# Who issues the down weights of a routed expert stage: SyncE behind the up weights, or ScalarE from its own DMA queue

## The chip, the cores and the metric

The kernel runs on one core of a Trainium2 chip, as one launch. The metric is device time in microseconds (us), the median of several executions. A time difference in the text is always against the kernel before. SP is SyncE, which here only issues DMA transfers; ACT is ScalarE, PE is TensorE, DVE is VectorE and POOL is GpSimd.

## The reference, cut to what matters

The program is a hybrid block (a gated delta rule and an mLSTM branch, then a hierarchical mixture of experts) followed by two layers of a second block. The change is in the mixture of experts:

```
for grp in range(N_GROUPS):
    sl = slice(grp * EXPERTS_PER_GROUP, (grp + 1) * EXPERTS_PER_GROUP)
    hg = jnp.einsum("td,edf->tef", ht, w_gate[sl].astype(jnp.float32))
    hu = jnp.einsum("td,edf->tef", ht, w_up[sl].astype(jnp.float32))
    act = jax.nn.silu(hg) * hu * combine[:, sl, None]
    y = y + jnp.einsum("tef,efd->td", act, w_down[sl].astype(jnp.float32))
```

There are 512 tokens of width 1024, 32 experts of inner width 256, and each token goes to 2 experts. All is float32. The gate, up and down weights of one expert are 1 MB each (1024 KB), 96 MB in all.

## The kernel before

Tokens are sorted by expert. A slot is a pair of blocks of 64 rows, each with one expert. There are 24 slots (`MOE_SLOTS`), in an order in which two main slots (experts known when the program is built: 16 main slots for the 32 experts) are followed by one overflow slot (experts chosen at run time for blocks beyond the first 64 rows; most are empty). So slots 2, 5, 8, ... 23 are overflow slots, the others main.

Each engine runs its own loop over the slots, tied by semaphores. On PE, slot s is: `up(s)` (32 matmuls, line 1734: gate and up of both experts), `turn(s+1)` (8 transposes of the next rows, line 1723), `down(s-1)` (16 matmuls, line 1757), `turn_act(s)` (2 transposes, line 1744). The other PE names follow from this: `down(s)` comes only after `up(s+1)`. ACT does the Silu of a slot (line 1792) and then `rows_out(s-1)`, two copies of the down results out of PSUM (line 1786), which POOL scatters to memory.

Weights lie in two buffers for even and odd slots. `UP[s % 2]` takes four transfers of 1024 KB for a main slot (`up_load`, line 1650, four transfers: gate and up of two experts); `DOWN[s % 2]` takes two (`down_load`, line 1654): for even slots a part of W, for odd slots HN. A buffer is free when PE has read it: `up_load(s+2)` waits for `moe_up >= s+1` (end of `up(s)`), `down_load(s+1)` for `moe_down >= 2*s` (end of `down(s-1)`). SP issues both, for all main slots, in the order of its loop, in the queue that the profile calls q1. POOL issues the weights of the overflow slots, the gathers of rows and the scatters, in q0. ACT's queue is q10; before, the stage uses it only at its end, for the four reads of the results (line 1800).

The memory transfers of one queue are served in the order of issue. PE needs `up_load(s+2)` at the start of `up(s+2)`, and `down_load(s+1)` at the start of `down(s+1)`, which PE reaches only after `up(s+2)`.

Of the kernel before, what the change touches and what calls it, by code (L numbers as in the profile page):

```python
# [53 lines left out]
MOE_SLOTS = (NE + OVERFLOW) // 2  # L54
# [57 lines left out]
def build(nc, a, hn_rows, idx_rows, y_rows, out):  # L112
    with ExitStack() as ctx:
# [3 lines left out]
        def sem(name):  # L117
            return ctx.enter_context(nc.semaphore(name))
# [95 lines left out]
        moe_act, moe_add, moe_down = sem("moe_act"), sem("moe_add"), sem("moe_down")  # L214
# [1413 lines left out]
        def down_tile(s, x):  # L1628
            return DOWN[s % 2][:, 2048 * x:2048 * x + 2048]

        def is_main(s):
            return ORDER[s] < NE // 2
# [5 lines left out]
        def expert_rows(name, e):  # L1638
            return a[name][0, e].rearrange("(p k) n -> p (k n)", p=P)
# [8 lines left out]
        def up_load(sp, s, x):  # L1648
            for j, name in enumerate(("w_gate", "w_up")):
                sp.dma_start(up_tile(s, x, j), expert_rows(name, 2 * ORDER[s] + x)).then_inc(u_loaded[s % 2], 16)  # L1650

        def down_load(sp, s):
            for x in range(2):
                sp.dma_start(down_tile(s, x), expert_rows("w_down", 2 * ORDER[s] + x)).then_inc(d_loaded[s % 2], 16)

        def moe_sp(sp):
            for x in range(2):
                sp.wait_ge(*block1_after(MOE_AT + x - RING))
                up_load(sp, 0, x)
            sp.wait_ge(*block1_after(MOE_AT + 2 - RING))  # L1660
            down_load(sp, 0)
            up_load(sp, 1, 0)
            sp.wait_ge(hnt_done, 2 * NT)
            down_load(sp, 1)
            sp.wait_ge(hn_out, 16)
            up_load(sp, 1, 1)
            for s in range(MOE_SLOTS - 1):
                if s + 2 < MOE_SLOTS and is_main(s + 2):
                    sp.wait_ge(moe_up, s + 1)
                    for x in range(2):  # L1670
                        up_load(sp, s + 2, x)
                if s >= 1 and is_main(s + 1):
                    sp.wait_ge(moe_down, 2 * s)
                    down_load(sp, s + 1)
            sp.wait_ge(moe_up, MOE_SLOTS - 1)
            sp.wait_ge(moe_down, 2 * (MOE_SLOTS - 1))

# [102 lines left out]
        def moe_act_(act):  # L1780
            def rows_out(s):
                if s >= 2:
                    act.wait_ge(y_written[s % 2], 16 * (s // 2))
                for hf in range(2):
                    act.wait_ge(moe_down, 2 * s + hf + 1)
                    act.activation(YB[:, s % 2, hf * 512:(hf + 1) * 512], PS[6 + hf][:, :], ACT.Copy).then_inc(moe_yb, 1)

            for s in range(MOE_SLOTS):
                act.wait_ge(moe_up, s + 1)
                if s >= 2:  # L1790
                    act.wait_ge(moe_act, s - 1)
                act.activation(SG[:, s % 2, :], PS[2 + s % 2][:, 0:DE], ACT.Silu).then_inc(moe_sg, 1)  # L1792
                if s >= 1:
                    rows_out(s - 1)
            rows_out(MOE_SLOTS - 1)
            for j in range(2):
                act.wait_ge(y_written[j], 8 * MOE_SLOTS)
            by_token = y_rows[0:2 * S, :].rearrange("(k t p) d -> p t k d", k=2, t=NT)
            for t in range(NT):
                act.dma_start(YG[:, t, :, :], by_token[:, t, :, :]).then_inc(y_gathered[t], 16)  # L1800
# [923 lines left out]
        def block1_after(n):  # L2724
            if n in (B1 + 17, B1 + 18):
                return gd_intra, 8
            return (ada_part, 1) if n == ADA_DVE else (ada_acc, n + 1) if n < ADA_FIRST else (proj_done, BLOCK1_END[n - B1] + 1)
# [46 lines left out]
        @block.sync  # L2774
        def _(sp):
            for n in range(MID_AT + 1):
                if n == 1:
                    sp.wait_ge(pack1_in, N_PACK1)
                    sp.dma_start(X[:, :, :], a["x"].rearrange("b (t p) d -> p (b t) d", p=P)).then_inc(x_in, 16)
                load(sp, n, None, block1_parts(n), block1_after(n - RING) if n >= RING else None)  # L2780
            mid_load(sp)
            merge_sp(sp)
            moe_sp(sp)
            with sp.Fori(0, LAYERS) as L:
                for j in range(12, 12 + L_BLOCKS):
                    load(sp, LB + j, None, layer_parts(L, j), layer_after(L, j))
                for u in range(UNITS_D):
                    unit_load(sp, L, u)
            sp.wait_ge(h_ready, KC + 2 * NT)
            sp.dma_start(out.rearrange("b (t p) d -> p (b t) d", p=P), OUTB[:, :, :]).then_inc(out_written, 16)  # L2790
            sp.wait_ge(out_written, 16)
# [81 lines left out]
        def _(act):  # L2873
# [26 lines left out]
            router_act(act, own)  # L2900
            rope_tables_act(act)
            moe_act_(act)
            act.wait_ge(moe_add, KC)
            norm_act(act, own, 2)
# [91 lines left out]
```

## Time and profile before

| what | value |
|---|---|
| median of 3 runs | 3081.83 us (3080.43 to 3085.6) |
| the profiled execution's own time | 3077.33 us |
| its span | 3075.3 us |
| PE busy | 2858.7 us, 93% of the span |
| ACT busy | 606.9 us, 20% |
| q1 (SP's queue) | 285.23 MB, 26.1% of 16 engines' span |
| q10 (ACT's queue) | 5.39 MB, 0.5% |
| the expert stage | about 956 to 1271 us of the span |

A row of a window gives, for each engine, its busy time in that stretch and how many instructions it ran, then the granted TensorE clock as a share of full speed (1.00 is 2.4 GHz, 0.50 is 1.2 GHz), the mean busy share of the sixteen DMA engines and what they moved in GB/s. A row of a timeline gives start, duration, engine, line, operation, and in square brackets how long the engine had been idle and what ended it.

### The profile page before, as it was taken

What the parts mean: (1) busy time and instruction counts of PE and PEld (TensorE: products, weight loads), DVE (VectorE), ACT (ScalarE), POOL (GpSimd) and SP (SyncE); (2) the same over time, 40 slices, a digit from 0 to 9 for tenths busy, and PEclk for the clock granted to TensorE, in tenths of its full rate; (3) what the DMA queues carried; (4) which work ended last, traced back from release to release, by engine and by line L of the source; (5) the groups of instructions that cost most, each with busy time, mean ns of one, the idle gap of its engine ahead of it and who ended that gap; (6) DMA issues with size and microseconds to landing.
All of it is one profiled execution on the core that took longest, in us unless ns stands there. A gap on an engine that the chain in (4) does not pass through costs nothing.

```text
span 3075.3 us, 31589 instructions
## 1 busy us (share of the span) xinstructions
PE 2858.7 (93%) x12055; PEld 1698.0 (55%) x12055; DVE 1326.4 (43%) x1975; ACT 606.9 (20%) x1216; POOL 578.2 (19%) x439
## 2 busy tenths in 40 slices
PE   6999967969997999689999999999999999999998
PEld 4444442744544333234554468888545554588887
DVE  3355549367732111223411167771223212477741
ACT  2132230310111111132313022210122221222211
POOL 1000002321001233200000125453200000154451
PEclk8989978989997999899999999999999999999999
DMA  6110005169825999602101222222221111222221
GB/s 243 56 54 28 1 1 191 58 230 320 298 112 214 390 388 364 236 31 82 55 28 60 78 82 83 83 76 76 74 82 55 42 68 55 82 83 83 66 93 48
DMA packets 174721, 365.04 MB, mean 119 GB/s; under 512 B 16429, under 2 KB 96843, under 8 KB 160967
## 3 DMA queue, kind: packets, MB, share of 16 engines
q1 hardware_dynamic: 144032, 285.23, 26.1%
q0 software_dynamic: 28928, 72.41, 6.6%
q10 hardware_dynamic: 1613, 5.39, 0.5%
q8 instruction: 99, 1.62, 0.2%
q14 instruction: 49, 0.39, 0.0%
HBM read 403.49 MB, written 16.78 MB: 137 GB/s over the span
## 4 chain that ended last, share of the span: by engine, by line
PE 82%; DVE 8%; DMA 6%; issue 2%; ACT 2%; POOL 1%; ACTq 0%; SPq 0%; DVEq 0%; POOLq 0%
PE PSALL L526 33%; PE PSALL L2473 24%; PE PSALL L1734 5%; PE PSALL L1757 2%; DMA AR<-in_w_ada 2%; PE PSALL L467 2%; DMA W<-in_ada_w 2%; PE PSALL L2042 1%; PE PSALL L833 1%; PE PSALL L814 1%; PE PSALL L1206 1%; DVE TMP L505 1%; DVE AR L339 1%; PE PSALL L1723 1%; PE PSALL L431 1%
## 5 line engine op out<-in xcount | busy, mean ns | idle before, releaser
L526 PE MATMUL PSALL<-HN,W 128*128 128x512 f32 x1440 | 663.0, 612 | 8.6 <-DVE HN L508 7.7
L526 PEld LDWEIGHTS PSALL<-HN,W 128*128 128x128 f32 x1440 | 273.4, 196 | 353.0 <-issue 333.7
L526 PE MATMUL PSALL<-AR,W 128*128 128x512 f32 x752 | 327.6, 593 | 1.8 <-ACT AR L2341 1.8
L2473 PE MATMUL PSALL<-AR,W 128*128 128x256 f32 x1376 | 313.8, 379 | 4.9 <-DVE AR L2641 4.9
L2473 PEld LDWEIGHTS PSALL<-AR,W 128*128 128x128 f32 x1376 | 261.3, 190 | 41.1 <-issue 5.6
L526 PEld LDWEIGHTS PSALL<-AR,W 128*128 128x128 f32 x752 | 142.5, 190 | 181.2 <-issue 181.2
L2433 POOL TENSOR_TENSOR AR<-W 128x512 f32<-128x512 f32 x22 | 28.2, 1280 | 1004.9 <-DMA W<-in_w_up 794.1
L2473 PE MATMUL PSALL<-HN,W 128*128 128x256 f32 x672 | 158.7, 379 | 0.0
L526 PE MATMUL PSALL<-W,HN 128*128 128x512 f32 x320 | 142.1, 602 | 4.4 <-DVE W L1164 4.4
L2473 PEld LDWEIGHTS PSALL<-HN,W 128*128 128x128 f32 x672 | 127.7, 190 | 18.2 <-issue 1.0
L2473 PE MATMUL PSALL<-AR 128*128 128x256 f32 x528 | 118.9, 379 | 0.0
L2628 DVE TENSOR_SCALAR AR<-AR,VEC 128x512 f32<-128x512 f32 x88 | 111.4, 1266 | 5.3 <-ACT AR L2564 3.8
L2473 PEld LDWEIGHTS PSALL<-AR 128*128 128x128 f32 x528 | 100.3, 190 | 13.6
L526 PEld LDWEIGHTS PSALL<-W,HN 128*128 128x128 f32 x320 | 61.7, 194 | 81.8 <-issue 77.3
L2629 DVE SCALAR_TENSOR_TENSOR AR<-AR,VEC 128x512 f32<-128x512 f32 x88 | 99.9, 1136 | 3.1
L2630 DVE SCALAR_TENSOR_TENSOR AR<-AR,VEC 128x512 f32<-128x512 f32 x88 | 99.9, 1135 | 3.1
L2438 POOL TENSOR_TENSOR W<-W 128x512 f32<-128x512 f32 (+1 forms) x50 | 101.1, 2022 | 0.0
L1734 PE MATMUL PSALL<-AR 128*64 128x512 f32 x384 | 89.5, 621 | 7.5 <-DMA AR<-in_w_up,AR 3.7
L1734 PE MATMUL PSALL<-W,AR 128*64 128x512 f32 x384 | 87.6, 610 | 3.6 <-DMA W<-in_w_up,AR 2.2
L1812 DVE TENSOR_TENSOR AR<-PSALL,AR 128x256 f32<-128x256 f32 x24 | 10.2, 425 | 187.0 <-ACT AR L1792 187.0
L624 DVE TENSOR_TENSOR H<-H,TMP 128x512 f32<-128x512 f32 x24 | 18.7, 784 | 141.5 <-ACT TMP L609 141.3
L2473 PE MATMUL PSALL<-AR,HN 128*128 128x256 f32 x352 | 78.6, 379 | 0.0
(545 smaller groups left out, 3858.8 us busy)
## 6 DMA issues: line engine op xcount, KB each, us to landing
W<-in_w_up SPq DMA_DIRECT2D x60, 1024.0 KB
W<-in_w_in SPq DMA_DIRECT2D x24, 2048.0 KB
AR<-in_w_ada POOLq DMA_DIRECT2D x24, 2048.0 KB, 9.0
W<-in_w_down SPq DMA_DIRECT2D x16, 1408.0 KB
W<-in_ada_w SPq DMA_DIRECT2D x32, 512.0 KB, 5.6
W<-in_w_gate SPq DMA_DIRECT2D x16, 1024.0 KB
W<-in_w_down SPq DMA_DIRECT2D x16, 1024.0 KB
AR<-in_w_gate SPq DMA_DIRECT2D x16, 1024.0 KB
```

The costliest lines, as they stand in the source:

```text
L339: ins = dve.scalar_tensor_tensor(acc, w[:, k, :], c[:, k:k + 1], acc, ALU.mult, ALU.add)
L431: mm = pe.matmul(PS[4 + i % 2][32 * g:32 * g + 32, :], CACT[:, 0, k:k + 1].to_broadcast([P, 32]), MID[:, q, k % 2, :], start=(k < 4), stop ...
L467: pe.matmul(PS[6][:, :], ones, squares[:, c % 2, :], start=(c == 0), stop=(c in (NEXT_EARLY - 1, KC - 1)), skip_group_check=True).then_inc ...
L505: own(dve.scalar_tensor_tensor(TMP[:, c % 2, :], H[:, c, :], GAIN[:, j, c:c + 1], RSTD[:, :], ALU.mult, ALU.mult))
L526: mm = pe.matmul(o, l, r, start=(i == 0), stop=(i == len(products) - 1))
L1734: mm = pe.matmul(PS[2 + s % 2][r, :].rearrange("p (j n) -> p j n", j=2), XT[:, s % 2, k, r], up_cols(s, x, k), start=(k == 0), stop=(k == ...
L1757: mm = pe.matmul(PS[6 + hf][r, :], ACTT[:, s % 2, k, r], w[:, k, hf * 512:(hf + 1) * 512], start=(k == 0), stop=(k == 1))
L2438: pool.tensor_tensor(s3, a[0][0], a[1][0], ALU.subtract).then_inc(done, 1)
L2473: mm = pe.matmul(o, w[:, j, :], moving[:, j, :], start=(fresh and j == 0), stop=(j == n - 1), skip_group_check=True)
L2628: own(dve.tensor_scalar(acc, src[:, 0:S], conv_col(0, FT * x + p), None, ALU.mult))
L2629: own(dve.scalar_tensor_tensor(acc, src[:, 1:S + 1], conv_col(1, FT * x + p), acc, ALU.mult, ALU.add))
L2630: dve.scalar_tensor_tensor(acc, src[:, 2:S + 2], conv_col(2, FT * x + p), acc, ALU.mult, ALU.add).then_inc(ff_conv, 1)
```

## The change

`down_load(s+1)` for main slots with s >= 1 is no longer issued by SP but by ACT, right behind the two copies of `rows_out(s-1)`. It keeps its data, size and buffer. ACT has by then waited for `moe_down >= 2*s`, which is what SP waited for. The first two down loads (slots 0 and 1) stay on SP. The other 14 pairs move.

```
@@ moe_sp
                     sp.wait_ge(moe_up, s + 1)
                     for x in range(2):
                         up_load(sp, s + 2, x)
-                if s >= 1 and is_main(s + 1):
-                    sp.wait_ge(moe_down, 2 * s)
-                    down_load(sp, s + 1)
             sp.wait_ge(moe_up, MOE_SLOTS - 1)
             sp.wait_ge(moe_down, 2 * (MOE_SLOTS - 1))
@@ moe_act_
                 if s >= 1:
                     rows_out(s - 1)
+                    if s + 1 < MOE_SLOTS and is_main(s + 1):
+                        down_load(act, s + 1)
             rows_out(MOE_SLOTS - 1)
```

On SP, in the steady part of the stage, the program before has, from the up load of slot 4 (W) over the down loads of slots 3 (HN) and 4 (W), the up loads of slots 6 (W) and 7 (AR) to the down load of slot 6 (W):

```order
L1650 DMA W<-in_w_gate 128x2048
L1650 DMA W<-in_w_up 128x2048
L1654 DMA HN<-in_w_down 128x2048 x2
L1654 DMA W<-in_w_down 128x2048 x2
L1650 DMA W<-in_w_gate 128x2048
L1650 DMA W<-in_w_up 128x2048
L1650 DMA W<-in_w_gate 128x2048
L1650 DMA W<-in_w_up 128x2048
L1650 DMA AR<-in_w_gate 128x2048
L1650 DMA AR<-in_w_up 128x2048
L1650 DMA AR<-in_w_gate 128x2048
L1650 DMA AR<-in_w_up 128x2048
L1654 DMA W<-in_w_down 128x2048 x2
```

The changed program has at the same place on SP (second half of slot 4's up load, then slots 6 and 7):

```order
L1650 DMA W<-in_w_gate 128x2048
L1650 DMA W<-in_w_up 128x2048
L1650 DMA W<-in_w_gate 128x2048
L1650 DMA W<-in_w_up 128x2048
L1650 DMA W<-in_w_gate 128x2048
L1650 DMA W<-in_w_up 128x2048
L1650 DMA AR<-in_w_gate 128x2048
L1650 DMA AR<-in_w_up 128x2048
L1650 DMA AR<-in_w_gate 128x2048
L1650 DMA AR<-in_w_up 128x2048
```

The rows of line 1654 are gone; the up loads now stand behind each other alone. On ACT, in the first slots, the changed program has (1789 is the Silu, 1783 the copies; these were lines 1792 and 1786 before, with nothing between them):

```order
L1783 ACTIVATE AR<-PSALL 128x512 x2
L1654 DMA HN<-in_w_down 128x2048 x2
L1789 ACTIVATE AR<-PSALL 128x256
L1783 ACTIVATE AR<-PSALL 128x512 x2
L1654 DMA W<-in_w_down 128x2048 x2
L1789 ACTIVATE AR<-PSALL 128x256
L1783 ACTIVATE AR<-PSALL 128x512 x2
L1789 ACTIVATE AR<-PSALL 128x256
```

Each main slot's two down transfers now stand between the copies of one slot and the Silu of the next, and so in queue q10. The lines of functions behind `moe_sp` have numbers smaller by three in the changed kernel, and by one behind the insertion in `moe_act_`.

## Rows read from the trace of the kernel before

**Rows 1.** Page, the chain of waits: shares of the span by engine and line
```profile
PE 82%; DVE 8%; DMA 6%; issue 2%; ACT 2%; POOL 1%; ACTq 0%; SPq 0%; DVEq 0%; POOLq 0%
PE PSALL L526 33%; PE PSALL L2473 24%; PE PSALL L1734 5%; PE PSALL L1757 2%; DMA AR<-in_w_ada 2%; PE PSALL L467 2%; DMA W<-in_ada_w 2%; PE PSALL L2042 1%; PE PSALL L833 1%; PE PSALL L814 1%; PE PSALL L1206 1%; DVE TMP L505 1%; DVE AR L339 1%; PE PSALL L1723 1%; PE PSALL L431 1%
```

**Rows 2.** Windows of the expert stage: its start, then one period of three slots
```profile
956.00:1035.10 79.10, 63.53 (x282) 24.99 (x282) 11.88 (x22) 6.70 (x13) 22.84 (x23) 0.89 0.80 323
1081.40:1117.80 36.40, 36.40 (x175) 13.68 (x176) 6.41 (x12) 4.76 (x10) 12.06 (x12) 1.00 1.00 385
```

**Rows 3.** Timeline of PE: up of slots 2 to 5 and 7, then down(6)
```profile
990.42 7.09 PE L1734 MATMUL PSALL<-W,AR 128*64 128x512 f32 x32 [2.16 <-DMA W<-in_w_up,AR]
...
1005.39 8.78 PE L1734 MATMUL PSALL<-AR 128*64 128x512 f32 x32 [2.77 <-DMA AR<-in_w_up]
...
1019.21 7.09 PE L1734 MATMUL PSALL<-W,AR 128*64 128x512 f32 x32
...
1035.13 9.85 PE L1734 MATMUL PSALL<-AR 128*64 128x512 f32 x32 [3.72 <-DMA AR<-in_w_up,AR]
...
1062.14 7.09 PE L1734 MATMUL PSALL<-AR 128*64 128x512 f32 x32
...
1070.25 3.65 PE L1757 MATMUL PSALL<-W,AR 128*64 128x512 f32 x16
```

**Rows 4.** Timeline of SP: issues from the up load of slot 7 on
```profile
1045.02 0.33 SPq L1650 DMA_DIRECT2D AR<-in_w_gate  x1
...
1046.34 0.72 SPq L1650 DMA_DIRECT2D AR<-in_w_up  x1
1049.69 0.80 SPq L1654 DMA_DIRECT2D W<-in_w_down  x2
1061.82 0.81 SPq L1654 DMA_DIRECT2D HN<-in_w_down  x2
...
1081.39 0.33 SPq L1650 DMA_DIRECT2D W<-in_w_gate  x1
```

**Rows 5.** Timeline of ACT: second copy of rows_out(4), then the next Silu
```profile
1049.70 0.60 ACT L1786 ACTIVATE AR<-PSALL 128x512 f32<-128x512 f32 x1 [1.06 <-PE PSALL L1757]
1057.15 0.38 ACT L1792 ACTIVATE AR<-PSALL 128x256 f32<-128x256 f32 x1 [6.85 <-PE PSALL L1734]
```

**Rows 6.** Queues, 994 to 1001: packets, MB, share of 16 engines
```profile
q0 software_dynamic: 205, 1.55, 53.1%
q1 hardware_dynamic: 197, 1.43, 48.6%
```

**Rows 7.** All queues, 1049 to 1061: total traffic
```profile
DMA packets 944, 5.00 MB, mean 417 GB/s; under 512 B 313, under 2 KB 313, under 8 KB 356
```

**Rows 8.** q1 from 1045.0 to 1062.1, 1098.5, 1134.9, 1171.2, 1207.6, 1244.0; then q0
```profile
q1 hardware_dynamic: 841, 6.19, 90.4%
...
q1 hardware_dynamic: 2485, 18.14, 86.1%
...
q1 hardware_dynamic: 4211, 30.71, 86.9%
...
q1 hardware_dynamic: 5988, 43.67, 87.7%
...
q1 hardware_dynamic: 7708, 56.21, 88.0%
...
q1 hardware_dynamic: 9444, 68.84, 88.2%
q0 software_dynamic: 9025, 6.02, 9.5%
```

**Rows 9.** q1 from 983.1 to 1005.4, the up load of slot 3
```profile
q1 hardware_dynamic: 708, 5.23, 56.3%
```

**Rows 10.** ACT's own issues before (line 1800): duration ns min/median/max
```profile
L1800 ACTq DMA_DIRECT2D AR<-y_rows x4: 402/488/492, 1279.3 to 1280.7; - x4
```

More of the change, by code:

```diff
@@ L1671, in moe_sp @@
                         up_load(sp, s + 2, x)
-                if s >= 1 and is_main(s + 1):
-                    sp.wait_ge(moe_down, 2 * s)
-                    down_load(sp, s + 1)
             sp.wait_ge(moe_up, MOE_SLOTS - 1)
@@ L1794, in moe_act_ @@
                     rows_out(s - 1)
+                    if s + 1 < MOE_SLOTS and is_main(s + 1):
+                        down_load(act, s + 1)
             rows_out(MOE_SLOTS - 1)
```

## The prediction

> **What bounds the kernel now.** I read the chain of waits first. PE holds 82% of it and DMA 6% [rows 1]; the expert matmuls (lines 1734 and 1757) are 7% of the span. Then the windows of the expert stage. In the start (956 to 1035) PE is busy 63.5 of 79.1 us; in a period of three slots it is busy 36.40 of 36.40 us, and in that same row the DMA share is 1.00 [rows 2]. So in the steady part PE is the bound and the sixteen DMA engines are just behind it: weights land shortly before they are used. Then the timeline of PE: at slots 2, 3 and 5 it waited 2.16, 2.77 and 3.72 us for up weights [rows 3]. After 2.16 us the 32 matmuls of `up` took 7.09 us as without a wait; after 2.77 us they took 8.78 and after 3.72 us 9.85 us, so 1.69 and 2.76 us more [rows 3]. From slot 6 on there is no wait.
>
> Nothing in the steady part waits for a down weight, since PE does not stand still there. `down_load(6)` was issued at 1049.69 [rows 4] and used at 1070.25 [rows 3], 20.6 us later, though it stood behind 4.19 MB of up weights. The up load has less room: slot 7's was issued from 1045.02 to 1047.06 [rows 4] and used at 1062.14 [rows 3]. That is the asymmetry on which the forecast rests: what is late is the up load, and what the change hurries is the down load.
>
> **The change part by part.** *SP* loses 14 waits and 28 issues. SP waits most of the time, so its 0.80 us for a pair [rows 4] is worth nothing. The order of SP's waits was also the order in which PE ends its steps, so no up load was held back by a down wait: 0 us.
>
> *ACT* gets 28 issues. ACT's own issues took 0.49 us each [rows 10], so about 1.0 us for a pair, right behind a copy that starts at 1049.70. The next Silu comes 6.85 us after the copy's end [rows 5]. 0.60 + 1.0 us fit in that gap: 0 us. If the issue took longer than some 7 us, the Silu and then PE would be late; nothing comes near that.
>
> *When the down load now starts.* SP issued it at 1049.69, in the same moment as the second copy; ACT will issue it behind that copy's dispatch, so at most 0.6 us later. The issue hardly moves. What moves is its place: it no longer stands behind the up load of 4.19 MB issued 4.7 us earlier, but beside it in q10.
>
> *What two full queues do to each other.* From 994 to 1001 both q0 and q1 had weights queued: 1.55 and 1.43 MB, that is halves [rows 6]. The total rate of full engines is 417 GB/s [rows 7], and one queue alone reaches it nearly (q1 has 90.4% of the engines in its first window [rows 8]), so a second one adds nothing. A down pair is 2.10 MB, 5.0 us at 417 GB/s. If q10 and q1 share by halves, the up load loses 5.0 us provided at least 2.10 MB of it are outstanding when q10 starts. With 4.19 MB issued at T, and q10 issued at T+5.3 at the latest, less than 5.3 us x 417 = 2.2 MB can be through, and the start of both has the same delay. So nearly the full 5.0 us are lost. This hits the up loads of slots 7, 10, 13, 16, 19 and 22, each of which has a down load issued 4.7 us behind it; slot 4 belongs to the start, below. The other down load of a period (slot 7's, issued at 1061.82, when slot 7's up load is to be used at 1062.14) meets little of any up load: 0.
>
> The Trainium skill ("DMA: Bandwidth & Descriptors", section "Queues, rings and completion order") says that each DMA engine goes round-robin between the queues that have work, a packet at a time. By that rule the halves seen in the trace [rows 6] hold for q1 and q10 too; the trace agrees for q0 and q1 and does not show q1 beside a full q10. Were it served in order of issue across queues, the loss would be 0 in place of 5.0 us.
>
> *How much room the up load had.* From 1045.0, when q1 was nearly drained, I count what q1 moved until the start of each of these `up`s, and take off what had to be through: 4.19 MB for slot 7, and 12.58 MB (two up loads, two down loads) more for each period. What is left is down weights that were served behind the up load [rows 8]: 6.19 - 4.19 = 2.00 MB for slot 7, 18.14 - 16.78 = 1.36 for slot 10, 30.71 - 29.36 = 1.35 for slot 13, then 1.73, 1.68 and 1.73. At 417 GB/s: 4.8, 3.3, 3.2, 4.1, 4.0, 4.1 us, together 23.6 of room against 6 x 5.0 = 30.2 needed. But the last of sixteen engines ends later than the mean: at slot 3, where PE did wait, q1 had moved 5.23 MB from 983.1 to 1005.4 when the 4.19 were complete [rows 9], 1.04 MB or 2.5 us too much. So the room is smaller by 0 to 2.5 us per slot. I take 2.0, near that row but under it because q0 was busy beside q1 there. The stalls are then 5.0 - (4.8 - 2.0) = 2.2, and 3.7, 3.8, 2.9, 3.0, 2.9 us: 18.5 together. The ends are 6.6 (no lag) and 21.6 us (2.5 of lag).
>
> *The clock.* Waits of this size are where the trace shows the slower `up`. By [rows 3] slot 7 (2.2 us) would lose nothing, slots 10 and 13 2.76 each, slots 16, 19 and 22 1.69 each: 10.6 us more, so 29.1 in all. Against this, a stall gives the queues time: the DMA engines were full in that period [rows 2], so each period longer by 2 to 3 us starts with a shorter backlog, and the room of the later slots grows towards slot 7's 2.00 MB. With that in full, every stall is 2.2 us without loss of clock: 13.2 us. I take the middle of 13.2 and 29.1, 21 us.
>
> *The start.* `down_load(3)` will share with the up load of slot 4, which PE used at 1019.21 without a wait [rows 3]; at most 5.0 us are lost there, plus up to 2.76 of clock. But slot 5 then waited 3.72 us for POOL's transfer and lost 2.76 us of clock [rows 3], 6.5 us, and a later slot 4 takes its time out of that wait. The bounds are -4 and +5; I take 0.
>
> *Three queues at once.* q0 is small in the steady part (6.02 against 68.84 MB [rows 8]); its gathers and empty overflow loads would get a third in place of a half for some us. Taken at 0 within a range of 0 to +3 us.
>
> *Sum.* 0 + 0 + 21 + 0 = +21 us. The profiled execution took 3077.3 us and would take 3098; the median of the runs is 4.5 us above that execution, so I forecast 3081.8 + 21 = 3103 us. Bounds from the terms: 6.6 - 4 = +3 at the low end; 30.2 (no room at all) plus 6 x 2.76 and 3 at the high end, +50.
>
> **The rivals.** *No change (3082, within 0.2%).* Either the up load keeps its turn, because the queue that is ahead is served on, or the sixteen engines end evenly and the backlog relief does the rest: the stall falls from 6.6 towards 1.2 us (six times slot 7's 0.2). For it: no down load was late, so there is nothing to win either. Against it: the halves in [rows 6] and the lag in [rows 9]. The Trainium skill (same page, section "Issuing engines are not separate DMA queues") says that issuing from several engines saves only the sequencer's time; read alone that gives this rival. The full rate in [rows 7] agrees with it on the total, but says nothing on which transfer comes first.
>
> *Faster (3075).* One mechanism: at slot 5. If slot 4's up load, now beside a down load, makes SP's next up load start later and POOL's overflow weights for slot 5 thereby land before PE comes, the wait of 3.72 and the 2.76 of clock go, -6.5 us. It decides if the six later stalls are together under 0.3 us, which needs the rival above to hold as well. 3081.8 - 6.5 = 3075.
>
> *Much slower (3125 and more).* The down pair gets more than half, or the lag grows with two queues: stalls of 5.0 us at six slots with 2.76 of clock each are 46.6 us, 3128. Against it: equal packets of 8 KB in both queues.
>
> *The change doesn't do what it says.* ACT waits in `rows_out` also for a scatter of POOL. If that came late, the down load would start later and meet less of the up load: 3082. In the trace ACT's copies waited for PE [rows 5], so this is small and lies in the first rival.
>
> **How the numbers follow.** What a measurement of this kernel can tell from no change is about 0.2%, 6 us. Forecast 0.70, no change 0.16, faster 0.06, much slower 0.08. Of the forecast's own range (3087 to 3119, from 6.6 to 37 us) nearly all lies beyond 3088. So faster 0.06, same 0.18, slower 0.76. The range that holds 8 in 10 is 3083 to 3119: it leaves out about half of the no-change case with the faster one, and the much slower one.
>
> **What would show it.** In the changed profile: the expert stage from 956 on longer by 15 to 30 us and all else equal; q10 with 29.4 MB more and q1 that much less; between 1050 and 1060 q1 and q10 with equal traffic; PE waiting 2 to 4 us before line 1731 at slots 7, 10, 13, 16, 19, 22 with the up transfer of SP as releaser; `up` matmuls of 8.8 to 9.9 us and a granted clock of 0.50 after some of these; no wait before line 1754. The forecast is wrong if these slots show no wait (then sharing or room is misjudged), if q1 has clearly more than q10 while both are full, or if waits are at the overflow slots or before `turn` (then the third queue was the mistake). ACT's Silu more than a microsecond behind PE's `up` would mean that the issue on ACT costs what I left out.

## The result and the profile after

The changed kernel took 3110.94 us (3103.54 to 3112.26, 3 runs) against 3081.83; the ratio is 1.0082 with a 95% interval of 1.0059 to 1.0104. Timed again in five rounds (e8 below): 1.0086, 1.0067 to 1.0105, or +26 us. It is slower, as forecast. The medians differ by 29.1 and 26.6 us, against a forecast of +21.

The profiled execution has a span of 3109.1 us, 33.8 more than before. Not all of it is the change. I measure the expert stage from the start of `up(0)` to the start of `up(23)`: 963.84 to 1256.17 before, 973.36 to 1289.94 after, so 292.33 and 316.58 us, +24.25. The other 9.5 us lie ahead of the stage, in code that is the same; in the second profile of the change (e8) the stage began at 964.70, 0.9 us later than before. See the last section.

The page's chain of waits, to be set against [rows 1]:

```profile
PE 79%; DMA 9%; DVE 7%; issue 2%; ACT 2%; POOL 1%; SPq 0%; ACTq 0%; DVEq 0%; POOLq 0%
PE PSALL L526 34%; PE PSALL L2472 24%; PE PSALL L1731 4%; DMA W<-in_w_up 3%; DMA AR<-in_w_up 2%; DMA AR<-in_w_ada 2%; DMA W<-in_ada_w 2%; PE PSALL L467 2%; PE PSALL L2041 1%; PE PSALL L1206 1%; PE PSALL L833 1%; PE PSALL L814 1%; DVE TMP L505 1%; PE PSALL L1754 1%; PE PSALL L540 1%
```

DMA's part went from 6 to 9%, and two lines are new near its head: the up weights (`in_w_up`) of even (W) and odd (AR) slots. No down weight is among them.

The timeline of PE, where each row is an `up` (line 1731 now) with the wait before it; slots 2, 3, 4, 7, 10, 13, 16, 19 and 22, against [rows 3]:

```profile
1001.34 7.09 PE L1731 MATMUL PSALL<-W,AR 128*64 128x512 f32 x32 [3.33 <-DMA W<-in_w_up,AR]
...
1015.39 7.09 PE L1731 MATMUL PSALL<-AR 128*64 128x512 f32 x32 [1.86 <-DMA AR<-in_w_up]
...
1033.42 8.78 PE L1731 MATMUL PSALL<-W,AR 128*64 128x512 f32 x32 [4.46 <-DMA W<-in_w_up]
...
1075.77 9.88 PE L1731 MATMUL PSALL<-AR 128*64 128x512 f32 x32 [4.21 <-DMA AR<-in_w_up]
...
1117.78 8.78 PE L1731 MATMUL PSALL<-W,AR 128*64 128x512 f32 x32 [2.77 <-DMA W<-in_w_up]
...
1158.68 8.78 PE L1731 MATMUL PSALL<-AR 128*64 128x512 f32 x32 [2.75 <-DMA AR<-in_w_up]
...
1198.65 7.09 PE L1731 MATMUL PSALL<-W,AR 128*64 128x512 f32 x32 [1.82 <-DMA W<-in_w_up]
...
1236.35 7.09 PE L1731 MATMUL PSALL<-AR 128*64 128x512 f32 x32 [1.25 <-DMA AR<-in_w_up]
...
1276.29 8.61 PE L1731 MATMUL PSALL<-W,AR 128*64 128x512 f32 x32 [3.49 <-DMA W<-in_w_up]
```

The waits stand at the slots named in the prediction and nowhere else in the steady part, and no `down` there waited for its weights. The second number of a row is the duration of the 32 matmuls: 7.09 is the undisturbed one. The window of the first 3.2 us behind slot 7's wait shows why it is 9.88 there: the granted clock (third number from the end) is 0.50, the 1.2 GHz level, where it was 1.00 in the whole period before [rows 2].

```profile
1075.80:1079.00 3.20, 3.20 (x8) 0.97 (x10) 0.00 (x0) 0.00 (x0) 0.00 (x0) 0.50 1.02 411
```

At slot 10, where `up` took 8.78 us, the fall came later: the first 1.2 us still had a granted clock of 0.99, the next 1.5 us had 0.50.

```profile
1117.80:1119.00 1.20, 1.20 (x6) 0.47 (x8) 0.00 (x0) 0.00 (x0) 0.56 (x1) 0.99 0.95 389
1119.00:1120.50 1.50, 1.50 (x6) 0.49 (x4) 0.00 (x0) 0.00 (x0) 0.00 (x0) 0.50 0.98 399
```

ACT's timeline (against [rows 5]) shows the moved issue behind the second copy, and the Silu behind it:

```profile
1059.05 0.60 ACT L1783 ACTIVATE AR<-PSALL 128x512 f32<-128x512 f32 x1 [1.06 <-PE PSALL L1754]
1059.06 0.82 ACTq L1654 DMA_DIRECT2D W<-in_w_down  x2
1066.50 0.38 ACT L1789 ACTIVATE AR<-PSALL 128x256 f32<-128x256 f32 x1 [6.85 <-PE PSALL L1731]
```

Both issues took 0.82 us beside the copy; the Silu waited 6.85 us for PE, as before. The down load was issued 4.69 us behind the up load, whose first issue was at 1054.37; before it was 4.67 us [rows 4]. So its time of issue did not move.

The queues from 1064 to 1074, when both had weights (packets, MB, share of 16 engines), against [rows 6] and [rows 8]:

```profile
q10 hardware_dynamic: 268, 1.94, 47.6%
q1 hardware_dynamic: 274, 1.97, 47.0%
q0 software_dynamic: 500, 0.18, 6.8%
```

Halves, to 2%. And the traffic from the issue of slot 7's up load to its use, 1054.4 to 1075.8:

```profile
q1 hardware_dynamic: 622, 4.44, 50.4%
q10 hardware_dynamic: 392, 2.92, 33.9%
q0 software_dynamic: 1218, 1.25, 17.1%
```

While q1 brought 4.44 MB, q10 brought 2.92 MB that nobody was waiting for. PE used its up weights 21.4 us after their issue; before, it used them after 17.1 us, without a wait.

### The profile page after: what moved, and what is told of

Read it like the earlier page. It is cut to its first block, busy times and chain, and to the rows that moved or that the text cites. A ratio compares the mean times of both kernels' runs of the same rounds, so it can differ in the third digit from the quotient of the medians.

```text
span 3109.1 us, 31589 instructions
## 1 busy us (share of the span) xinstructions
PE 2869.7 (92%) x12055; PEld 1703.5 (55%) x12055; DVE 1323.0 (43%) x1975; ACT 606.7 (20%) x1216; POOL 578.3 (19%) x439
## 4 chain that ended last, share of the span: by engine, by line
PE 79%; DMA 9%; DVE 7%; issue 2%; ACT 2%; POOL 1%; SPq 0%; ACTq 0%; DVEq 0%; POOLq 0%
PE PSALL L526 34%; PE PSALL L2472 24%; PE PSALL L1731 4%; DMA W<-in_w_up 3%; DMA AR<-in_w_up 2%; DMA AR<-in_w_ada 2%; DMA W<-in_ada_w 2%; PE PSALL L467 2%; PE PSALL L2041 1%; PE PSALL L1206 1%; PE PSALL L833 1%; PE PSALL L814 1%; DVE TMP L505 1%; PE PSALL L1754 1%; PE PSALL L540 1%
## 5 line engine op out<-in xcount | busy, mean ns | idle before, releaser
L1731 PE MATMUL PSALL<-W,AR 128*64 128x512 f32 x384 | 92.8, 639 | 17.4 <-DMA W<-in_w_up 12.6
L624 DVE TENSOR_TENSOR H<-H,TMP 128x512 f32<-128x512 f32 x24 | 16.5, 692 | 143.6 <-ACT TMP L609 143.5
## 6 DMA issues: line engine op xcount, KB each, us to landing
AR<-in_w_up SPq DMA_DIRECT2D x16, 1024.0 KB, 11.3
```

The costliest lines, as they stand in the source:

```text
L1731: mm = pe.matmul(PS[2 + s % 2][r, :].rearrange("p (j n) -> p j n", j=2), XT[:, s % 2, k, r], up_cols(s, x, k), start=(k == 0), stop=(k == ...
```

## The experiments

All times are against the kernel before on the same chip. The stage is `up(0)` to `up(23)` in each profile. Its difference is the sharper measure for this change, since it leaves out what varies ahead of the stage. But each length is that of one execution: the two profiles of the change differ by 2.0 us, and the kernel before has only one, so differences of 2 to 4 us are not told from 0 by the stage alone. The intervals of the whole time say that e3, e4, e6, e7 and e9 are a little slower than before, and e2 not.

| kernel | ratio, 95% interval | stage, us | against before |
|---|---|---|---|
| before | | 292.33 | |
| the change, first profile | 1.0082 (1.0059 to 1.0104) | 316.58 | +24.3 |
| e8: the change again | 1.0086 (1.0067 to 1.0105) | 318.54 | +26.2 |
| e1: only the first down load of a period on ACT | 1.0085 (1.0064 to 1.0106) | 320.03 | +27.7 |
| e2: only the second on ACT | 1.0005 (0.9991 to 1.0020) | 295.22 | +2.9 |
| e3: all on ACT, the first one later | 1.0020 (1.0006 to 1.0034) | 296.43 | +4.1 |
| e4: half of the first one on ACT | 1.0017 (1.0003 to 1.0031) | 300.47 | +8.1 |
| e5: up loads on ACT, down loads on SP | 1.0085 (1.0065 to 1.0106) | 323.28 | +31.0 |
| e6: slot 5's weights ahead of slot 4's | 1.0017 (1.0004 to 1.0030) | 294.57 | +2.2 |
| e7: the same at slots 3 and 5 | 1.0021 (1.0007 to 1.0036) | 298.98 | +6.7 |
| e9: slot 4's down load behind slot 6's up load | 1.0019 (1.0004 to 1.0034) | 296.46 | +4.1 |

**e1 and e2: which down load.** A period has two main down loads. Each kernel leaves one on SP and gives the other to ACT.

```
# e1, on SP                                   # e1, on ACT behind rows_out(s - 1)
if s >= 1 and is_main(s + 1) and s % 3 == 0:   if ... is_main(s + 1) and s % 3 == 2:
# e2: the two conditions change places
```

> ACT issues only the down loads of slots 3, 6, 9, ... 21, which come 4.7 us behind an up load; SP keeps those of slots 4, 7, ... 22. Theory (the up load loses its turn to the down load beside it): as the changed kernel, +20 to +26 us in the stage against before, PE waiting for up weights at slots 4, 7, 10, 13, 16, 19, 22. Rival (any down load in a third queue costs, by POOL's transfers being served less): about half of it, +12 us. Rival (nothing but run-to-run spread): 0.

> ACT issues only the down loads of slots 4, 7, ... 22, which come when no up load is outstanding; SP keeps the others behind the up loads. Theory: within 3 us of before, no new wait on PE from slot 6 on. Rival (third queue or ACT's issue work costs): +12 us, half of the change.

e1 has all of the loss (+27.7 in the stage) with half of the moved issues; its waits are 4.38, 3.77, 3.72, 3.95, 2.06, 1.43 and 3.49 us at slots 4, 7, ... 22. e2 has none: its interval holds 1, and from slot 6 on no `up` waits. ACT does the same work in both, and both use q10. So neither ACT's issue nor the third queue is the price, but the place beside an up load. (e1's +27.7 is above the 20 to 26 of its expectation, by no more than two profiles of one kernel differ.) These are `up` of slots 6 and 7 in e2:

```profile
1056.68 7.09 PE L1734 MATMUL PSALL<-W,AR 128*64 128x512 f32 x32
...
1068.81 7.09 PE L1734 MATMUL PSALL<-AR 128*64 128x512 f32 x32
```

The second starts 12.13 us behind the first, the undisturbed step. Its stage is 2.9 us longer by waits in the start (6.33 at slot 5 for 3.72).

**e3: the same queue, a later time.** The edit is against the changed kernel.

```
 act.activation(SG[...], ..., ACT.Silu).then_inc(moe_sg, 1)
+if s >= 3 and s % 3 == 0:
+    down_load(act, s)
 if s >= 1:
     rows_out(s - 1)
-    if s + 1 < MOE_SLOTS and is_main(s + 1):
+    if s + 1 < MOE_SLOTS and is_main(s + 1) and s % 3 == 0:
         down_load(act, s + 1)
```

> As the changed kernel, all down loads on ACT, but those of slots 3, 6, 9, ... are issued behind the next slot's Silu, some 7.5 us later, when the up load beside them is nearly through. Theory: the stalls go, within 4 us of before (0 to +4, since the tail of the up load still shares). Rival (ACT's queue or ACT's issue work is the cost, not the place beside the up load): +20 us or more, as the changed kernel.

The theory's case, at its edge: +4.1 us in the stage against 0 to +4, and a ratio of 1.0020 for the whole time. ACT issues slot 6's pair behind the Silu of slot 6 now:

```profile
1044.99 0.38 ACT L1789 ACTIVATE AR<-PSALL 128x256 f32<-128x256 f32 x1 [6.85 <-PE PSALL L1731]
1044.99 0.82 ACTq L1654 DMA_DIRECT2D W<-in_w_down  x2
```

Four fifths of the loss in the stage go, with every moved down load still in q10. Small waits stay in the steady part: 0.85, 1.12 and 0.69 us at slots 10, 13 and 22, at the full clock. The expectation put such waits down to the tail of the up load; that was not tested apart.

**e4: half of the bytes.**

```
-    down_load(sp, s + 1)
+    down_load(sp, s + 1, (1,) if s % 3 == 2 else (0, 1))     # on SP
+    if ... is_main(s + 1) and s % 3 == 2:
+        down_load(act, s + 1, (0,))                          # on ACT
```

> One of the two transfers (1 MB) of the down loads of slots 3, 6, 9, ... goes to ACT, all else on SP. The up load then loses at most 2.5 us where the room was some 2 us. Theory: PE's waits at slots 7 to 22 are 0 to 1.5 us each and the clock does not fall, +2 to +6 us in all, much less than half of the changed kernel's +24. Rival (cost in proportion to the bytes): +12 us.

+8.1 us in the stage is above the theory's 2 to 6 and below the 12 of proportion. Slots 6, 7, 13, 19 and 22 waited 0.66 to 1.27 us at the full clock, slot 16 not at all, but slot 10 waited 3.17 us, and `up` took 8.78 there:

```profile
1108.67 8.78 PE L1734 MATMUL PSALL<-W,AR 128*64 128x512 f32 x32 [3.17 <-DMA W<-in_w_up]
```

The room is there, but smaller and less even than I had counted. Slot 10's 3.17 us are more than the 2.5 us that the half could take by the theory, and PE also waited 1.72 us for a gather before `turn(7)`; no run shows why.

**e5: the queues change places.**

```
 # SP: the up loads and their wait are taken out, the down loads stay
 # ACT, behind the Silu of slot s
+if s + 2 < MOE_SLOTS and is_main(s + 2):
+    for x in range(2):
+        up_load(act, s + 2, x)
```

> The queues change places: ACT issues the up loads (behind the Silu of the slot that frees them), SP keeps the down loads with its old wait. Theory (two full queues share by halves, whichever engine issues): the up load again loses some 5 us to the down load beside it, so +20 to +28 us, as the changed kernel, with waits at slots 4, 7, 10, 13, 16, 19, 22. Rival (what costs is ACT's work for down loads, or SP's queue is served behind ACT's): near before, under +8 us.

+31.0 us in the stage, the most of all and above the 20 to 28 of the expectation, with the waits at the same slots (4.12, 3.75, 3.79, 3.92, 2.58, 3.17 and 3.03 us). From 1068 to 1078, q10 and q1 again have halves, with up weights in q10 this time:

```profile
q10 hardware_dynamic: 276, 2.00, 47.8%
q1 hardware_dynamic: 268, 1.94, 47.2%
q0 software_dynamic: 411, 0.18, 6.3%
```

So neither queue has precedence, and the loss is there whichever of the two engines issues the down loads. By the whole time e5 and the change cost the same (1.0085 and 1.0086). The stage was 5 to 7 us longer than in the change; e5's profile is of the slowest of its 6 executions (3125.71 us), and no run says whether the difference is more than spread.

**e8: the change once more.**

> The changed kernel once more, beside these. Theory: +22 to +28 us, with waits at slots 4, 7, 10, 13, 16, 19, 22 in the profile. Rival (part of its first +29 us was the part of the program ahead of the stage, which began the stage 9.5 us later in that profile): nearer +24 than +29.

+26.2 us in the stage; waits of 4.41, 3.95, 2.91, 3.45, 2.52, 1.41 and 3.12 us, again at slots 4 to 22. Here the whole time says +26.6 and the stage +26.2, so the first median of +29.1 had some 3 us of spread from elsewhere, which is what the rival in this expectation says. The size does not decide for it: +26.6 is as near to +29 as to +24. The waits are where the theory puts them.

**e6, e7 and e9: can the order of turns win something?** If a transfer out of turn costs, one put better might gain. The target was the wait of slot 5 [rows 3].

```
# e6, SP, at s == 3, ahead of down_load(sp, 4)     # e9, SP
+sp.wait_ge(u_chosen[1], 64)                       +if s == 4:
# e7: e6, and POOL ahead of slot 2's down weights  +    down_load(sp, 4)   # and not at s == 3
+pool.wait_ge(u_loaded[1], 128)
```

> Kernel before, but SP holds the down load of slot 4 (and so the up load of slot 6) back until slot 5's overflow up weights have landed. The wait of slot 5 (3.72 us and 2.76 us of clock in the profile of before) is there since POOL's weights share with SP's, which are needed later. Theory (order of turns decides): that wait goes, a stall of up to 2 us comes at slot 6, -3 to -6 us. Rival (the start is bound by bytes alone): 0 to +2 us, the wait only moves to slot 6.

> As the last one, and POOL holds slot 2's overflow down weights back until slot 3's up weights have landed. Theory: the wait of slot 3 (2.77 us and 1.69 us of clock) shrinks too, while down of slot 2 may come up to 2 us late: -4 to -9 us against before. Rival (POOL's later transfers, queued behind the held ones, come too late): 0 to +5 us, with waits before turn or down.

> Kernel before, but SP issues the down load of slot 4 behind the up load of slot 6, some 8 us later and with no wait added, so that slot 5's overflow up weights share with less. Theory (the held-back up load, idle engines from its added wait, was what spoiled the version that waited for slot 5): slot 5's wait (3.72 us and 2.76 us of clock) shrinks by 2 us or more, slot 6 keeps its room, stage shorter by 2 to 6 us. Rival (the start is bound by bytes alone): the wait moves to down of slot 4 or to slot 6, stage -1 to +2 us.

None gained. The rivals named the right direction and the right kind of wait, though e7's +6.7 and e9's +4.1 us are above the rivals' 5 and 2 us. In all three slot 5 no longer waited, and the time came back at another step. e6, slots 5 and 6:

```profile
1030.83 7.09 PE L1736 MATMUL PSALL<-AR 128*64 128x512 f32 x32
...
1049.74 9.48 PE L1736 MATMUL PSALL<-W,AR 128*64 128x512 f32 x32 [6.71 <-DMA W<-in_w_up]
```

e9, where the down weights of slot 4 (line 1759 there) are now the late ones:

```profile
1048.64 5.85 PE L1759 MATMUL PSALL<-W,AR 128*64 128x512 f32 x16 [7.96 <-DMA W<-in_w_down]
```

In e7 the gather for slot 4 stood behind POOL's added wait (issued at 1008.99, before at 992.56), and `turn(4)` waited for it:

```profile
1026.34 1.97 PE L1727 MATMUL PSALL<-MK,AR 128*128 128x128 f32 x8 [12.25 <-DMA AR<-hn_rows,AR]
```

e9, which adds no wait, is the clean case: while PE stood still before `down(4)`, the engines were full (DMA share 1.02), so PE waited for bytes and not for an issue.

```profile
1040.00:1048.00 8.00, 0.68 (x7) 0.48 (x5) 1.71 (x3) 0.01 (x1) 0.00 (x0) 0.68 1.02 418
```

e6 and e7 mix this with their added waits. In e6 SP's wait ended at 1027.9 and slot 6's up load was issued from 1028.7 on; from 1026 to 1033 the engines moved 230 GB/s, against 417 when full [rows 7]:

```profile
DMA packets 326, 1.61 MB, mean 230 GB/s; under 512 B 117, under 2 KB 117, under 8 KB 142
```

No version beat the kernel before; better orders of the start than these three were not tried.

## Why the prediction was right, step by step

**The asymmetry and the mechanism held.** In the change the late transfer is the up load, never a down load; the down load, issued at the same time, only went from behind the up load to beside it. Shown by e1 (all of the loss with one of the two pairs), e2 (none), e3 (the loss goes with the time of issue, in the same queue) and the halves in the queue rows of the change and e5.

**SP and ACT at 0 held.** SP issued slot 7's up load at 1054.37, where `up(5)` ended. ACT's 0.82 us hid in the 6.85 us gap, and e2 has half of these issues at no cost.

**The stalls.** Forecast for slots 7, 10, 13, 16, 19 and 22: 2.2, 3.7, 3.8, 2.9, 3.0, 2.9, together 18.5 us. Measured: 4.21, 2.77, 2.75, 1.82, 1.25, 3.49, together 16.3 (e8: 17.4). The sum came out near, the single terms did not.

*Slot 7.* It waited 4.21 us (e8: 3.95) for a forecast of 2.2. What was mis-sized is its room. The 2.00 MB [rows 8] come from a kernel in which slot 5 had waited 3.72 us, and POOL's down weights of slot 5, issued at 1031.8 and 1033.1, were out of the way when slot 7's up load was issued at 1045.0. In the change slot 5 does not wait, as the working on the start says, and POOL issued these weights at 1047.69 and 1048.99, some 6 us ahead of that up load; they landed near 1057, with POOL's scatter and gather behind them. The queues in the first 4.7 us from its issue, before (1045 to 1049.7) and after (1054.4 to 1059.1):

```profile
q1 hardware_dynamic: 176, 1.31, 78.7%
q0 software_dynamic: 77, 0.12, 6.9%
...
q0 software_dynamic: 495, 1.05, 59.7%
q1 hardware_dynamic: 108, 0.75, 41.9%
```

q0's 0.93 MB more are 2.2 us at 417 GB/s, about what slot 7 waited above the forecast. With the room of slot 10, which has POOL's weights beside it before as well, the sum would have given 3.7 us. No experiment took these transfers away alone, so this rests on the rows; e1 and e8 have them too (1.09 and 1.07 MB of q0 in the same stretch) and waits of 3.77 and 3.95 us.

The second down load of the period, which I had set to 0, is at most some 0.4 us of it, though q10 had moved 0.82 MB of it when slot 7's up weights were in. In e1 it stays in q1 behind the up load, and slot 7 still waited 3.77 us. The queues of e1 from that up load's issue to its use, 1045.6 to 1066.6:

```profile
q1 hardware_dynamic: 708, 5.14, 60.0%
q10 hardware_dynamic: 288, 2.10, 23.9%
```

The same rows bear on the lag of the last engine: q1 had moved 0.95 MB beyond the 4.19 of the up load. Up to 0.25 MB of this can be older (the change's q1 moved 4.44 with nothing behind), so the lag was 1.7 to 2.3 us for the 2.0 taken.

*The other slots, and the relief.* For slots 10 to 22 the forecast without relief was 16.3 us. Measured were 12.1 in the change and 13.4 in e8. The engines do get time to spare: a period of the change, against the second row of [rows 2], has a DMA share of 0.89 for 1.00.

```profile
1097.82:1138.80 40.98, 38.21 (x175) 14.12 (x176) 6.41 (x12) 4.79 (x10) 12.04 (x12) 0.96 0.89 342
```

That this is what made the stalls shorter was not tested. e1 and e5 have the same conflict, and their stalls at these slots come to 14.7 and 16.5 us, with no fall over slots 7, 10 and 13. Full relief, 2.2 us at each slot without loss of clock, came in none of these four profiles.

Slot 22 is back at 3.49 us (e8: 3.12). SP's issues of its up load took 1.29 and 1.63 us there, where slot 7's took 0.43 each:

```profile
1256.45 1.29 SPq L1650 DMA_DIRECT2D W<-in_w_gate  x1
1257.78 1.63 SPq L1650 DMA_DIRECT2D W<-in_w_up  x1
```

The kernel before has such an issue at the same slot, with no wait behind it, so the change did not bring it, and what it costs is already in the room of [rows 8]. Whether it is why slot 22 waits longer than slot 19 was not tested.

```profile
1227.76 2.38 SPq L1650 DMA_DIRECT2D W<-in_w_gate  x1
```

**The clock.** Forecast 10.6 us without relief, measured by the durations above: 2.79 + 1.69 + 1.69 + 0 + 0 + 1.52 = 7.7 us (e8: 9.5). That lies between my two ends, 0 and 10.6, but slot 7 had 2.79 us of it where I had none, and the other five had 4.9 for 10.6 (e8: 6.8).

**The start.** Forecast 0 within -4 and +5. Waits and slow `up`s of slots 2 to 5 were 8.65 + 4.45 = 13.1 us before and 9.65 + 1.69 = 11.3 after, -1.8: slot 4 waited 4.46 us, and slot 5's wait was gone, as the working said.

**The sum.** 16.3 + 7.7 - 1.8 = 22.2 us; `turn(4)` waited 1.29 us for a gather, which is the third queue's term (0 to +3), and `up(0)` was 0.23 us longer: 23.7 of the stage's 24.25.

**What was luck.** The forecast of 21 took the middle between full relief (13.2) and none (29.1), without a row that says where between. The six slots cost 24.0 us (e8: 26.9), and two errors met in that number: slot 7 cost 7.0 us for 2.2, and the other five 17.0 (e8: 20.2), where the sum without relief has 26.9. So the direction, the mechanism and the slots were foreseen; that the size came out within a few us is partly luck. In the forecast's own range, 3087 should be 3088 (3081.8 + 6.6), and no working gives its upper end of 37 us.

## What to carry to other kernels

Here a second DMA queue added no rate to full engines (409 GB/s with q1 and q10 full, 417 with nearly all of it in q1) and took away the order. Where weights land only a few microseconds ahead of their use, a transfer with much room belongs behind the one with little, in the same queue, or must be issued when the urgent one is through. And before hurrying a transfer, ask whether anybody waits for it: here the down weights were used 20.6 us after their issue and nobody waited for them, while the up weights had 1 to 3 us of room, estimated from the traffic.

## What the runs showed that was not expected

The part ahead of the stage is the same code in all kernels, but the stage began anywhere from 950.46 us (e3) to 978.62 us (e5) into the span. The runs of the kernel before went from 3068.06 to 3092.94 us in one group of 23. A change of a few microseconds in one stage is better read from that stage's length than from the whole time; e3's profiled span was 3066.0 us, 9.3 shorter than before's 3075.3, while its stage was 4.1 us longer.

The length of a wait alone does not tell whether the clock falls behind it. Of waits of nearly one length, some were followed by an `up` of 7.09 us (3.33 at slot 2 of the change, 2.94 at slot 3 of e5) and some by one of 8.78 us (2.06 at slot 16 of e1, 2.77 at slot 10 of the change). So [rows 3] could not give the clock's term at a single slot; the sum over six slots was 2.9 us (e8: 1.1) below the 10.6 of the forecast without relief.
